# A down projection computed as Strassen's seven block products instead of a plain product

## The diff under test

The three groups remain, and each is cut into four blocks: two halves of its input features (4, 4 and 3 tiles), two halves of the output features, two halves of the tokens. Seven products of blocks take the place of eight, in seven steps per group; a step is one product for four output tiles, 512 tokens each. Four of the seven (the third, fifth, sixth and seventh) add to what an earlier step left in the same PSUM banks. After every step VectorE adds the four banks to one half of `x_mid`. The block sums of the weights are made from raw units: the first by VectorE (`rows_summed`), the others by GpSimd. The block sums of the activations are made by VectorE in place in one raw buffer, and the blocks are split one or two steps ahead into three places. ScalarE now makes the high parts of the weights, GpSimd the low parts, by 128x512 (128x384 in the last group). In the last group the squares and sums for the next norm go by halves of 512.

```diff
+DOWN_STEPS = (1, 2, 6, 5, 7, 3, 4)
+DOWN_CHUNKS = (4, 4, 3)
+BLOCKS = 7 * len(DOWN_CHUNKS)
+BLOCK_PLACE = (0, 1, 2, 0, 1, 2, 0, 2, 0, 1, 2, 0, 1, 2, 1, 2, 0, 1, 2, 0, 1)
+
+
+def down_index(g, s, q):
+
+    return 7 * FF + 28 * g + 4 * s + q
+
+
+def down_bank(g, s, q):
+
+    return 4 * ((g + s + 1) % 2) + q
+
+
...
+def block_is_late(b):
+
+    e = block_before(b)
+    return e is not None and e == b - 2
+
+
+def down_target(s, q):
+
+    return {0: (q, 0), 1: (q, 0), 2: (q, 1), 3: (q + 4, 1), 4: (q + 4, 1), 5: (q, 1), 6: (q + 4, 0)}[s]
+
+
+HALVES_READY = (1, 4, 5, 6)
...
+        act_raw = full("act_raw", 0)
+        block_places = [[at(f"act_block{k}_{part}", [P, 4, HALF], R(r, kib + 8 * i), F32R) for i, part in enumerate(("high", "low"))]
+                        for k, (r, kib) in enumerate(((1, 0), (1, 16), (3, 0)))]
+        act_corner = at("act_corner", [P, 4, HALF], R(3, 16))
+        units_early, units_late = at("down_units_early", [P, 2, 1024], R(3, 24)), at("down_units_late", [P, 4, 1024], R(4, 16))
+        row_sums, row_changes = at("down_row_sums", [P, 4, HALF], R(4, 0)), at("down_row_changes", [P, 4, HALF], R(4, 8))
...
+        def down_weights(g, s, q):
+
+            width, p = DOWN_CHUNKS[g] * P, DOWN_STEPS[s]
+            if p in (5, 6):
+                return (row_sums if p == 5 else row_changes)[:, q, 0:width]
+            first = 0 if p in (1, 7) else width
...
+        def act_block(g, second, late):
+
+            kh = DOWN_CHUNKS[g]
+            return act_raw[:, second * kh:(second + 1) * kh, half_of(late)]
+
...
+        def block_source(b):
+
+            g, p = b // 7, DOWN_STEPS[b % 7]
+            return corner_block_of(g) if p == 6 else act_block(g, *{1: (0, 0), 2: (1, 0), 5: (0, 0), 7: (0, 1), 3: (1, 1), 4: (1, 0)}[p])
+
+        def block_split(b):
+            return [t[:, 0:DOWN_CHUNKS[b // 7]] for t in block_places[BLOCK_PLACE[b]]]
...
+                    sp.wait_ge(*block_low.at(17 + 7 * (g - 1) + (5 if r < 4 else 7)))
...
+                sp.dma_start(act_raw[:, r], act_scratch(m)).then_inc(act_loaded(m)[0], 16)
+
+            def load_down_unit(g, m):
+                if g:
+                    sp.wait_ge(*weight_low.at(down_index(g - 1, 5 if m < 4 else 6, m % 4) + 1))
...
+                u = STAGE["dn0"][0] + 8 * g + m
+                sp.dma_start(down_unit(m), a["weights"][source_of(u)]).then_inc(down_unit_loaded(g, m)[0], 16)
...
+            def down_lowered(g, s, q):
+                k = down_index(g, s, q)
+                pool.wait_ge(*weight_high.at(k + 1))
+                H, L = down_slot(g, s, q)
+                nc.gpsimd.tensor_tensor(L, down_weights(g, s, q), f32(H), ALU.subtract).then_inc(weight_low.semaphore, 1)
+
+            def row_changed(g, q):
+                pool.wait_ge(*row_sum.at(4 * g + q + 1))
+                nc.gpsimd.tensor_tensor(down_weights(g, 2, q), down_weights(g, 0, q), down_weights(g, 3, q), ALU.subtract).then_inc(weight_sum.semaphore, 1)
+
+            def second_row_changed(g, q):
+                nc.gpsimd.tensor_tensor(down_weights(g, 4, q), down_weights(g, 4, q), down_weights(g, 0, q), ALU.subtract).then_inc(weight_sum.semaphore, 1)
+
+            def first_row_changed(g, q):
+                pool.wait_ge(*weight_low.at(down_index(g, 1, q) + 1))
+                pool.wait_ge(*weight_sum.at(4 * FF + 12 * g + q + 1))
+                nc.gpsimd.tensor_tensor(down_weights(g, 5, q), down_weights(g, 5, q), down_weights(g, 2, q), ALU.add).then_inc(weight_sum.semaphore, 1)
+
+            for g in range(3):
+                for s in range(7):
+                    for q in range(4):
+                        down_lowered(g, s, q)
+                        if s == 1:
+                            row_changed(g, q)
+                        if s == 2:
+                            second_row_changed(g, q)
+                        if s == 3:
+                            first_row_changed(g, q)
...
             for u in (u0, u0 + 1):
-                pool.wait_ge(s_load[u % 2], 16 * (u // 2 + 1 - FF // 2))
-                pool.wait_ge(*product_done.at(7 * FF - 2 + 2 * (u - u0)))
+                pool.wait_ge(s_load[u % 2], 16 * (u // 2 + 1 - FF // 2 - 9))
+                pool.wait_ge(*product_done.at(down_index(2, 6, 1 + 2 * (u - u0)) + 1))
...
+            def down_product(g, s, q):
+
+                k, b, r = down_index(g, s, q), 7 * g + s, 28 * g + 4 * s + q
+                bank, chunks = down_bank(g, s, q), DOWN_CHUNKS[g]
+                pe.wait_ge(*weight_low.at(k + 1))
+                if q == 0:
+                    pe.wait_ge(*block_low.at(17 + b + 1))
+                if r == 3:
+                    pe.wait_ge(*copied.at(2 * FF))
+                elif 2 <= r < 8:
+                    pe.wait_ge(*result_read.at(5 * (FF - 1) + {2: 1, 4: 2, 5: 3, 6: 4, 7: 5}[r]))
+                elif r >= 8:
+                    pe.wait_ge(*result_read.at(5 * FF + r - 7))
+                (wH, wL), (H, L) = down_slot(g, s, q), block_split(b)
+                added = s in (2, 4, 5, 6)
+                for c in range(chunks):
+                    columns = slice(c * P, (c + 1) * P)
+                    nc.tensor.matmul(ps[:, bank], wH[:, columns], H[:, c], start=not added and c == 0, stop=False, skip_group_check=added)
+                    before_last = nc.tensor.matmul(ps[:, bank], wH[:, columns], L[:, c], start=False, stop=False, skip_group_check=added)
+                    last = nc.tensor.matmul(ps[:, bank], wL[:, columns], H[:, c], start=False, stop=c == chunks - 1, skip_group_check=added)
+                if s == 6:
+                    before_last.then_inc(s_mm, 2 * MM_PER_UNIT)
+                last.then_inc(product_done.semaphore, 1)
 
             for g in range(3):
-                pairs0 = sum(FF_GROUPS[:g])
-                gemm(f"dn{g}", act_groups[g], lambda r, p0=pairs0: (s_actl, p0 + r + 1), last_results_read if g == 0 else None)
+                for s in range(7):
+                    for q in range(4):
+                        down_product(g, s, q)
+            pe.wait_ge(*down_read(2, 5, 3))
...
+            def block_high_of(b):
+
+                g, s = b // 7, b % 7
+                act.wait_ge(*product_done.at(block_freed(b) + 1))
+                if s < 2:
+                    for r in range(s * DOWN_CHUNKS[g], (s + 1) * DOWN_CHUNKS[g]):
+                        act.wait_ge(*act_loaded(8 * g + r))
+                elif s != 5:
+                    act.wait_ge(*block_changed(g, {2: "corner", 3: "change", 4: "late", 6: "less"}[s]))
+                nc.scalar.activation(block_split(b)[0], block_source(b), ACT.Copy).then_inc(block_high.semaphore, 1)
+
+            def unit_heightened(g, s, q):
+
+                k = down_index(g, s, q)
+                act.wait_ge(*product_done.at(k - 3))
+                if s in (0, 6):
+                    act.wait_ge(*down_unit_loaded(g, q if s == 0 else q + 4))
+                elif s == 3:
+                    act.wait_ge(*row_sum.at(4 * g + q + 1))
+                elif s != 1:
+                    act.wait_ge(*weight_sum.at(4 * FF + 12 * g + {2: 0, 4: 4, 5: 8}[s] + q + 1))
+                nc.scalar.activation(down_slot(g, s, q)[0], down_weights(g, s, q), ACT.Copy).then_inc(weight_high.semaphore, 1)
+
+            def half_squared(s, q):
+
+                i = 4 * HALVES_READY.index(s) + q
+                m, late = down_target(s, q)
+                act.wait_ge(*down_read(2, s, q))
+                await_at_least(act, s_psum, i - 3)
+                nc.scalar.activation(half_place(i), x2[:, m, half_of(late)], ACT.Square).then_inc(s_psq, 1)
+                if s >= 5:
+                    nc.scalar.activation(h2H[:, m], x2[:, m], ACT.Copy, scale=V(G_PLE + m)).then_inc(s_h, 1)
+
+            block_high_of(0)
             gate_silu(n, 0)
-
-            def act_high(m):
-                g, r = ff_group(m)
-                act.wait_ge(*act_loaded(m))
-                nc.scalar.activation(act_groups[g][0][:, r], act_raw[g][:, r], ACT.Copy).then_inc(s_acth, 1)
-
-            act.wait_ge(*product_done.at(product_index(n, 3) + 1))
-            for m in range(6):
-                act_high(m)
+            unit_heightened(0, 0, 0)
+            unit_heightened(0, 0, 1)
+            block_high_of(1)
             gate_silu(n, 1)
-            for m in range(6, FF):
-                act_high(m)
-
-            act.wait_ge(s_mm, mm_count("dn1", 7, 1))
-            act.dma_start(p_in[:], a["pT"]).then_inc(s_x2, 16)
-            act.wait_ge(s_x2, 32)
-            for c in range(2):
-                nc.scalar.activation(pH[:, c], p_in[:, c], ACT.Copy).then_inc(s_ph, 1)
-            split_x(2, x2, h2H, G_PLE, updated("dn2"))
+            unit_heightened(0, 0, 2)
+            unit_heightened(0, 0, 3)
+            for t in range(BLOCKS):
+                s, squares = t % 7, t >= BLOCKS - 7 and t % 7 in HALVES_READY
+                if t + 2 < BLOCKS and not block_is_late(t + 2):
+                    block_high_of(t + 2)
```

(216 more changed lines are left out.)

9 lines of the change are left out of this document (1 added, 8 removed).

## What the kernel has to compute

```python
h2 = rmsnorm(x, norm_ffn_g[li])
x = x + (jax.nn.silu(h2 @ w_ffn_gate[li]) * (h2 @ w_ffn_up[li])) @ w_ffn_down[li]
h3 = rmsnorm(x, norm_ple_g[li])
x = x + jax.nn.sigmoid(h3 @ w_ple_gate[li]) * (p[li].astype(x.dtype) @ w_ple_proj[li])
```

## The kernel as it stood

| | |
|---|---|
| Time, median of 3 runs | 2591.7 us (2589.51 to 2594.03) |
| Span of the profiled execution | 2589.0 us |
| TensorE matmul busy | 2528.3 us (98%) |
| VectorE busy | 1510.4 us (58%) |
| GpSimd busy | 1111.7 us (43%) |
| ScalarE busy | 907.8 us (35%) |
| Chain of waits, shares | TensorE 84%, VectorE 9%, ScalarE 3%, GpSimd 1% |

### Profiler output for the unedited kernel

How to read it: one execution, slowest core, us unless ns; L and a number is a source line. 1 busy time by engine, 2 the same in 40 slices (tenths; PEclk the granted TensorE clock), 3 DMA queues, 4 the chain that set the end, 5 groups by cost and what they waited for, 6 DMA issues and landing times.

```text
span 2589.0 us, 33751 instructions
## 1 busy us (share of the span) xinstructions
PE 2528.3 (98%) x13150; PEld 2099.2 (81%) x13150; DVE 1510.4 (58%) x1831; ACT 907.8 (35%) x1277; POOL 1111.7 (43%) x794
## 2 busy tenths in 40 slices
PE   8999999999999899999999999999999999999998
PEld 6878888787788678888888887788888787898986
DVE  5685723576554786766752254667874433556565
ACT  5254245322322433333320022346551421444432
POOL 3454523211343488888844343333345423111134
PEclk9999999999999999999999999999999999999999
DMA  3110121111441122222252222311132321000033
GB/s 138 46 34 33 46 78 41 58 38 46 163 146 49 49 74 94 78 82 90 74 194 97 65 62 69 108 43 41 49 114 81 117 65 39 20 18 19 19 112 122
DMA packets 54076, 188.28 MB, mean 73 GB/s; under 512 B 5568, under 2 KB 9920, under 8 KB 52544
## 3 DMA queue, kind: packets, MB, share of 16 engines
q1 hardware_dynamic: 47744, 151.28, 17.6%
q10 hardware_dynamic: 6208, 35.27, 3.6%
HBM read 154.02 MB, written 32.51 MB: 72 GB/s over the span
## 4 chain that ended last, share of the span: by engine, by line
PE 84%; DVE 9%; ACT 3%; issue 2%; POOL 1%; DMA 0%; ACTq 0%; SPq 0%; DVEq 0%; POOLq 0%
PE ps L807 11%; PE ps L809 11%; PE ps L808 11%; PE ps L878 5%; PE ps L880 5%; PE ps L879 5%; PE ps L1138 5%; PE ps L1140 5%; PE ps L1139 5%; PE ps L1318 2%; PE ps L1073 1%; PE ps L1051 1%; PE ps L1308 1%; PE ps L1340 1%; PE ps L1342 1%
## 5 line engine op out<-in xcount | busy, mean ns | idle before, releaser
L589 POOL TENSOR_TENSOR derived_vectors<-w_staged 1x1 f32<-1x1 f32 x170 | 42.0, 247 | 1330.1 <-PE ps L809 602.3
L594 POOL TENSOR_TENSOR w_low<-w_staged,w_high 128x1024 fp32r<-128x1024 f32 x170 | 459.8, 2705 | 13.3
L878 PE MATMUL ps<-h_mix_high,w_high 128*128 128x512 f32 x688 | 278.8, 405 | 0.0
L880 PE MATMUL ps<-h_mix_high,w_low 128*128 128x512 f32 x688 | 269.5, 392 | 0.0
L879 PE MATMUL ps<-h_mix_low,w_high 128*128 128x512 f32 x688 | 269.0, 391 | 0.0
L590 POOL CAST w_high<-w_staged 128x1024 fp32r<-128x1024 f32 x170 | 175.9, 1035 | 0.0
L880 PEld LDWEIGHTS ps<-h_mix_high,w_low 128*128 128x128 f32 x688 | 129.6, 188 | 27.8
L878 PEld LDWEIGHTS ps<-h_mix_high,w_high 128*128 128x128 f32 x688 | 130.1, 189 | 26.2 <-issue 0.4
L879 PEld LDWEIGHTS ps<-h_mix_low,w_high 128*128 128x128 f32 x688 | 130.0, 189 | 25.4 <-issue 0.2
L1993 DVE TENSOR_TENSOR x_mid<-ps,x_mid 128x512 f32<-128x512 f32 (+1 forms) x64 | 43.8, 688 | 162.6 <-PE ps L809 162.6
L807 PE MATMUL ps<-act_high,w_high 128*128 128x512 f32 x352 | 137.1, 389 | 0.8 <-DVE act_low L1944 0.8
(11 more groups left out here) (521 smaller groups left out, 6903.5 us busy)
## 6 DMA issues: line engine op xcount, KB each, us to landing
w_staged<-weights_in SPq DMA_DIRECT2D x186, 512.0 KB, 3.6
w_staged_late<-weights_in SPq DMA_DIRECT2D x22, 512.0 KB, 4.2
gates_loaded<-gates ACTq DMA_DIRECT2D x8, 1024.0 KB, 7.3
gates<-tmp SPq DMA_DIRECT2D x16, 512.0 KB, 2.6
act_raw<-gates SPq DMA_DIRECT2D x16, 512.0 KB, 8.0
gates<-gates_staged_late SPq DMA_DIRECT2D x22, 256.0 KB, 2.0
x_in<-xT_in SPq DMA_DIRECT2D x8, 512.0 KB, 8.1
x_mid<-xT_in ACTq DMA_DIRECT2D x1, 4096.0 KB, 14.8
```

What stands on the lines that cost most here:

```text
L594: nc.gpsimd.tensor_tensor(w_low[:, j], w_staged[:, j], f32(w_high[:, j]), ALU.subtract).then_inc(s_split, 1)
L878: nc.tensor.matmul(ps[:, bank], wH, h1H[:, c, tok], start=(c == 0), stop=False)
L880: done = nc.tensor.matmul(ps[:, bank], wL, h1H[:, c, tok], start=False, stop=(c == DC - 1))
```

## Expected

The prediction took the down projection as bound by TensorE alone before the change; 29.7 us saved and about 26 given back gave 2588 us, between 2568 and 2606 (faster 0.43, same 0.25, slower 0.32).

## Timing with the edit

Run time went up by 0.66%.

The changed kernel takes 2607.1 us (2606.1 to 2608.7), against 2590.6 us for the kernel before on the same chip: ratio 1.0066, 95% interval 1.0053 to 1.0078. It is slower by 16.5 us.

The account below looks back on a forecast made before the run.

Parts of the forecast that it names:

- The saving: Down projection on TensorE: seven block products for eight leave 924 matmuls; the 132 that go are worth 29.7 us.
- the sum: Whole change: 29.7 us saved, about 26 us given back, so 2588 us.
- a fixed time per operation: Down projection: GpSimd 1.46 us a low part, 1.7 a weight sum; VectorE 3.1 a low part, 3.3 a block change.
- a lead of 6 us: In three steps of each seven GpSimd falls behind by 0.5 us a tile; only this lead covers it.
- at the entry: First group, step two: the second tile, due 13.5 us in, gets its weights at about 24 us, costing 10 us.
- the rest of the three groups: The other two group changes cost 3 and 2 us, GpSimd's pace about 2 us a group.
- at the next projection: VectorE's squares, sums and low parts of the last two steps cost about 5 us before that projection's banks are read.
- The named rival: Down projection: low parts and sums reach 1.8 us each; 38 us of waits, 2600 us; no own chance given.

## Looking back

### Why the prediction was wrong

The prediction was 2588 us, 2.6 us less than before by the same chip's runs; the kernel takes 2607.1 us, 16.5 us more, just beyond the stated range of 2568 to 2606 us.

**Main cause.** Operations on GpSimd that read SBUF and operations on VectorE with two inputs in SBUF do not run beside each other; they take turns, and the change raises the busy time of both engines in the down projection (VectorE 86 to 164 us, GpSimd 99 to 184 us). TensorE's weights and activation blocks come late, and its waits, 32.7 us more than before, together with the slow clock after the longer ones, 9.6 us, eat more than the 29.9 us of matmuls saved. With GpSimd's low parts cut to one column, nothing else changed, the kernel takes 2580.0 us, 27 us less. That cut takes away the low parts' own time together with the turns, so no run prices the turns alone. That it is the turns and not GpSimd's own speed is read from the traces: a low part of 128x512 takes 1.29 us when VectorE adds from PSUM, 3.3 us in turn with a 128x2048 operation of VectorE, and up to 7.5 us; alone, a low part and a weight change take 2.6 us per tile, within the 2.7 us that TensorE needs. Cut to one column, 53 low parts that met no such operation of VectorE took 0.18 to 0.21 us, while 30 ended 0.04 to 0.06 us after the VectorE operation that they met, whatever its length. The Trainium skill, page SBUF — State Buffer, section "SBUF: two separate sides", says that a VectorE operation with two SBUF inputs and a GpSimd operation that reads SBUF share a pair of ports as a lock that is held for the whole instruction. The trace agrees with its 1.29 and 2.28 us that become 3.3 on both.

**The saving was right.** 132 matmuls fewer, forecast at 29.7 us, are 29.9 us by the time between matmuls in the traces.

**Where the sum missed.** The prediction gave 26 us of the saving back; from the last gate and up matmul to the first of the product behind the next norm 47.8 us were given back: 32.7 us of waits, 9.6 us of slow matmuls and 5.5 us around the waits that are resolved only in part. The two steps below stand for the first two.

**The step that failed: a fixed time per operation.** The prediction gave GpSimd 1.46 us for a low part and 1.7 us for a weight change, VectorE 3.1 and 3.3 us for the low part and the change of an activation block, and added them up engine by engine. It let GpSimd fall behind by 0.5 us a tile and covered that with a lead of 6 us. As averages these times were not far off: low parts took 1.70 us, weight changes 1.67 us, VectorE's block operations only 2.6 us. But a low part took anything from 1.3 to 7.5 us, and the long ones fell where TensorE stood next in line: beside VectorE's wide blocks a GpSimd operation costs 3.3 us, so a tile costs up to 6.6. The waits came out at 12.2 us more at the entry (10 forecast), 13.1 us in the rest of the three groups (11 forecast) and 7.4 us more at the next projection (5 forecast): 32.7 us in place of 26. The kernel before had already shown the spread, which a mean hides; the low parts of its activations on VectorE, shortest, median and longest in ns:

```profile
L1944 DVE TENSOR_TENSOR act_low<-act_raw,act_high x22: 1212/1678/2714, 1300.0 to 1461.0; 128x1024 fp32r<-128x1024 f32 x22
```

**The term left out: the clock.** The prediction priced a wait at its own length. The waits of 12.3, 1.9, 2.6, 4.7 and 3.9 us were each followed by 7 to 13 matmuls that started 0.43 us apart instead of 0.23, at 1.2 GHz by the granted clock: 9.6 us, more than the 6.7 us by which the waits themselves were longer than forecast. The Trainium skill, page TensorE: Matmul & The Clock Gate, section "Part 1: The HAM clock gate", says that the clock is set by how busy the engine has been, and halved when it was idle. The trace agrees, with a granted clock of 0.50 between 1324 and 1332 us, in and behind the 12.3 us wait.

**The place at the entry was wrong too, and that its price came near is luck.** The prediction saw the second tile of the second step wait for VectorE's row sums behind three block changes. In fact the first tile waited: ScalarE's queue held the weight high parts behind an activation block that VectorE had not made yet, and GpSimd's low part, which could start only then, took 7.5 us.

```profile
1320.66 1.91 ACT L1904 ACTIVATE act_block_high<-act_corner 128x2048 fp32r<-128x2048 f32 x1 [10.09 <-DVE act_corner L2648]
```

With ScalarE's order changed alone, the wait moved to the second tile (10.5 us) and the time was 2607.1 us; with VectorE's order changed alone 2606.6; with both 2604.0. With both, TensorE waited 7.8 us for the second activation block instead: VectorE's row sums now came first, and its block operations took 3.3 us in turn with GpSimd instead of 2.28. With the low parts cut as well, 5.0 us of that wait were left, the price of the row sums coming first.

**The end.** Loading the next projection's weights sooner took a 4.7 us wait away and put a 7.1 us wait for VectorE in its place (2607.2 us, against 2604.0 without it): the squares, sums and low parts that VectorE still has to do after the last step set that stretch, and GpSimd's split of those weights, now under way before two of these low parts, made them take 5.33 us instead of 2.35.

**The named rival had the right mechanism and the same gap.** "GpSimd and VectorE slow each other" supposed 1.8 us an operation (1.7 measured on average) and 38 us of waits (32.7 more measured), hence 2600 us. Its price of the waits was high enough; the clock is missing from it as from the main sum.

Open: how the 27 us part between the turns and the low parts' own time; why GpSimd got no turn between six operations of VectorE in the 7.5 us case, while it gets one after each in others; what the two orders are worth once the low parts are gone (2580.0 against 2574.2 us, intervals that overlap a little); and about half of the 5.5 us. Moving part of either engine's work so that the turns vanish while all the work is done was not tried.

### What to carry to other kernels

Before moving elementwise work to VectorE and GpSimd, add the time of their operations on two inputs in SBUF together, as if one engine did them, and hold that sum against TensorE's time step by step; busy shares of 36% and 41% in this stretch of the old profile were not room for both. An estimate for the changed down projection, with the shortest time that each form of operation took in these traces: 138 us on GpSimd and 92 us on VectorE, 230 us together, against 209 us for 924 matmuls 0.227 us apart; before the change the same sum was about 100 us against 239. An addition from PSUM did not join in: it stayed at 0.68 us and left GpSimd at 1.28 us. Here the sum was too large, and reordering the queues mostly moved the wait. A wait can also be paid a second time in matmuls at the lower clock, as five of the 17 were here.

### What the runs showed of the hardware

- A GpSimd operation on one column took 0.18 to 0.21 us when no VectorE operation with two SBUF inputs ran; when one ran it took up to 2.24 us, and in 30 of 31 cases it ended 0.04 to 0.06 us after the end of VectorE's.
- GpSimd need not have two inputs for this: its copy of 128x1024 from SBUF to SBUF takes 1.03 us alone, and took 2.9 us beside VectorE's two low parts of `p`.
- In turns, both engines show the same 3.3 us, the VectorE operation too, though alone it takes 2.28 us: the time of an operation in the profile holds its wait for the turn.
- The clock fell after a wait of 1.9 us in one place of the changed kernel and did not after waits of 1.5 and 1.3 us in others; with GpSimd's low parts cut, it did not fall after one of 2.7 us.
